# A third projection joins the two that run while the normed input appears, and the gates' weights get narrow buffers

### What is the reference?

```python
hdn = rms_norm(x, norm_g[i]) * (1.0 + scale[:, None, :]) + shift[:, None, :]   # scale, shift from silu(c) @ ada_w
...
proj = h @ w_in
qkv, z, b_lin, a_lin = jnp.split(proj, [GDN_CONV_W, GDN_CONV_W + GDN_V_W, GDN_CONV_W + GDN_V_W + nh], axis=-1)
qkv = jax.nn.silu(causal_depthwise_conv(qkv, conv_w)).astype(f32)
q, k, v = jnp.split(qkv, [GDN_QK_W, 2 * GDN_QK_W], axis=-1)
...
q = jnp.repeat(l2norm(q.reshape(bsz, t, GDN_QK_HEADS, dh)), rep, axis=2) * (dh ** -0.5)
k = jnp.repeat(l2norm(k.reshape(bsz, t, GDN_QK_HEADS, dh)), rep, axis=2)
...
beta = jax.nn.sigmoid(b_lin.astype(f32))
g = -jnp.exp(a_log.astype(f32)) * jax.nn.softplus(a_lin.astype(f32) + dt_bias.astype(f32))
```

### Which lines change?

The gates' weights come as a tile of 48 columns into `wg_raw`, `wg_hi` and `wg_lo`. The key projection (J = 2) joins `first_pieces`: in each of the last four steps two of its pieces run behind the gates' and the query's. Its weights are the third load, issued among the modulation's; ScalarE makes their high part and GpSimd their low part. It accumulates in the banks `p_turn` and `p_pre`. In iteration 0 of the plan 48 slices instead of 32 stand ahead of `gcols`, and fewer stand between the steps behind it. The scratch memory for DMAs of the program is set to 1024.

```diff
@@ stage_norm, sync
                 if k == 1:
                     first_weights(1)
+                elif k == RING + 1:
+                    first_weights(2)
             constants()
-            next_weights()
@@ stage_norm, scalar
                 nc.scalar.activation(h_hi[:, k, :], h[:, k % 3, :], ACT.Copy).then_inc(hi_done, 1)
+                if k == RING:
+                    third_weights()
@@ plan
     if i == 0:
-        send(2 * 2 * KD)
+        send(3 * 2 * KD)
         out.extend([("gcols",), ("bcast", 0)])
-        send(14)
+        send(8)
         out.append(("edge", 0))
         for b in range(4):
             for what in ("decay", "dexp"):
                 out.append((what, 0, b))
-                send(2)
+                send(1)
         send(len(slices))
@@ stage_deltanet
         def job_bank(J, h):
-            return (p_mone, p_mtwo)[h] if J == 1 else p_job[h]
+            if J in (1, 2):
+                return (p_mone, p_mtwo)[h] if J == 1 else (p_turn, p_pre)[h][:]
+            return p_job[h]
@@ sync, load
-                    sp.dma_start(w_raw[:], io["w1"][J]).then_inc(w_in, 16)
+                    dst, src = (w_raw[:], io["w1"][J - 1]) if J else (wg_raw[:], io["wg1"])
+                    sp.dma_start(dst, src).then_inc(w_in, 16)
@@ gpsimd
+                pool.wait_ge(w_hi_done, 3)
+                nc.gpsimd.tensor_tensor(w_lo[:, 0, :], w_raw[:], w_hi[:, 0, :].bitcast(F32), ALU.subtract
+                                        ).then_inc(w_lo_done, 1)
@@ scalar
+                def third_weights():
+                    act.wait_ge(w_in, 48)
+                    nc.scalar.activation(w_hi[:, 0, :], w_raw[:], ACT.Copy).then_inc(w_hi_done, 1)
@@ tensor
-                    if k == 0 and J >= 2:
-                        pe.wait_ge(evac_done, 2 * (J - 1) + h + 1 if J > 2 else h + 1)
+                    if k == 0 and J > 3:
+                        pe.wait_ge(evac_done, 2 * (J - 1) + h + 1)
+                    elif k == 0 and J == 3:
+                        pe.wait_ge(evac_done, h + 1)
...
+                def gate_piece(h, k):
+                    if h == 0 and k == 0:
+                        pe.wait_ge(w_lo_done, 1)
+                    cut = slice(h * HALF, (h + 1) * HALF)
+                    bank = p_job[h][0:GATES, :]
+                    nc.tensor.matmul(bank, wg_hi[:, k, :], h_hi[:, k, cut], start=(k == 0), stop=False)
+                    nc.tensor.matmul(bank, wg_hi[:, k, :], h_lo[:, k, cut], start=False, stop=False)
+                    last = nc.tensor.matmul(bank, wg_lo[:, k, :], h_hi[:, k, cut], start=False, stop=(k == KD - 1))
+                    if k == KD - 1:
+                        last.then_inc(half_done, 1)
+
                 def first_pieces(k):
-                    for J in range(2):
-                        for h in range(2):
-                            piece(J, h, k)
+                    for h in range(2):
+                        gate_piece(h, k)
+                    for h in range(2):
+                        piece(1, h, k)
+                    if k >= KD // 2:
+                        for q in range(2):
+                            for h in range(2):
+                                piece(2, h, 2 * k - KD + q)
...
                         elif s[0] == "gcols":
                             pe.wait_ge(g_dve, 11)
                             pe.wait_ge(g_act, 5)
+                            pe.wait_ge(evac_done, 5)
@@ vector
                 def split(J):
                     dve.wait_ge(w_in, 16 * (J + 1))
-                    if J >= 2:
+                    if J >= 3:
                         dve.wait_ge(half_done, 2 * (J - 1))
-                    nc.vector.tensor_copy(w_hi[:, J % 2, :], w_raw[:]).then_inc(w_hi_done, 1)
+                    raw, hi, lo = (w_raw[:], w_hi[:, J % 2, :], w_lo[:, J % 2, :]) if J else (wg_raw[:], wg_hi[:], wg_lo[:])
+                    nc.vector.tensor_copy(hi, raw).then_inc(w_hi_done, 1)
...
-                split(2)
@@ kernel
-    nc = bacc.Bacc("TRN2", target_bir_lowering=False, num_devices=1)
+    nc = bacc.Bacc("TRN2", target_bir_lowering=False, num_devices=1, dynamic_dma_scratch_size=1024)
```

More of the change, by code:

```diff
@@ L35 @@
 EPS = 1e-6
+GATES = 48
 QK_HEADS = 8
@@ L104, in stage_norm, with sync @@
         lo_done = sem("a_lo_done")
-        def sync(sp, first_weights, next_weights, constants):
+        def sync(sp, first_weights, constants):
             sp.dma_start(cond[:], io["c"].broadcast_to([P, D])).then_inc(cond_in, 16)
@@ L120, in sync, with scalar @@
                     first_weights(1)
+                elif k == RING + 1:
+                    first_weights(2)
             constants()
-            next_weights()
-        def scalar(act):
+        def scalar(act, third_weights):
             act.wait_ge(cond_in, 16)
@@ L371, in stage_deltanet @@
         w_raw, w_hi, w_lo, tri, conv_w, adt = (keep[n] for n in ("w_raw", "w_hi", "w_lo", "tri", "conv_w", "adt"))
+        wg_raw, wg_hi, wg_lo = keep["wg_raw"], keep["wg_hi"], keep["wg_lo"]
         pre = sb("pre", [P, 2, TAPS - 1 + T])
@@ L502, in constants @@
                         sp.dma_start(dst, src).then_inc(cst, 16)
-                norm["sync"](sp, load, lambda: load(2), constants)
+                norm["sync"](sp, load, constants)
                 for i in range(N_IT):
@@ L632, in evac @@
                     act.wait_ge(half_done, 2 * J + h + 1)
+                    if J == 0:
+                        nc.scalar.activation(pre[0:GATES, 0, TAPS - 1 + h * HALF:TAPS - 1 + (h + 1) * HALF],
+                                             p_job[h][0:GATES, :], ACT.Copy).then_inc(evac_done, 1)
+                        return
                     nc.scalar.activation(pre[:, J % 2, TAPS - 1 + h * HALF:TAPS - 1 + (h + 1) * HALF], job_bank(J, h)[:],
                                          func).then_inc(evac_done, 1)
-                norm["scalar"](act)
+                def third_weights():
+                    act.wait_ge(w_in, 48)
+                    nc.scalar.activation(w_hi[:, 0, :], w_raw[:], ACT.Copy).then_inc(w_hi_done, 1)
+                norm["scalar"](act, third_weights)
                 def first_tap(i, j):
@@ L810, in _ @@
                         if s[0] == "slice":
-                            if job(i, s[1]) > 1:
+                            if job(i, s[1]) > 2:
                                 piece(job(i, s[1]), s[2], s[3])
@@ L824, in _ @@
                                 pe.wait_ge(nln, m)
+                            else:
+                                pe.wait_ge(evac_done, 6)
                             if i >= 1:
@@ L939, in split @@
                     dve.wait_ge(w_in, 16 * (J + 1))
-                    if J >= 2:
+                    if J >= 3:
                         dve.wait_ge(half_done, 2 * (J - 1))
-                    nc.vector.tensor_copy(w_hi[:, J % 2, :], w_raw[:]).then_inc(w_hi_done, 1)
+                    raw, hi, lo = (w_raw[:], w_hi[:, J % 2, :], w_lo[:, J % 2, :]) if J else (wg_raw[:], wg_hi[:], wg_lo[:])
+                    nc.vector.tensor_copy(hi, raw).then_inc(w_hi_done, 1)
                     dve.wait_ge(w_hi_done, J + 1)
-                    nc.vector.tensor_tensor(w_lo[:, J % 2, :], w_raw[:], w_hi[:, J % 2, :].bitcast(F32),
-                                            ALU.subtract).then_inc(w_lo_done, 1)
+                    nc.vector.tensor_tensor(lo, raw, hi.bitcast(F32), ALU.subtract).then_inc(w_lo_done, 1)
                 norm["vector"](dve, split)
@@ L2675, in _layout @@
     qk, vw = QK_HEADS * DH, V_HEADS * DH
-    first = [[(0, 2 * qk + 2 * vw, 16), (32, 2 * qk + 2 * vw + 16, 16)]]
-    conv = []
+    gates = [[(0, 2 * qk + 2 * vw, 16), (32, 2 * qk + 2 * vw + 16, 16)]]
+    first, conv = [], []
     for g in range(QK_HEADS + 1):
@@ L2705, in _layout @@
         "w1": _tiles(a["gdn_w_in"][0], first),
+        "wg1": _tiles(a["gdn_w_in"][0], gates, GATES)[0].reshape(P, KD, GATES),
         "conv_w": np.stack([np.stack([cw[:, c:c + P].transpose() for c in own], axis=1) for own in conv], axis=1),
@@ L2743, in build @@
             for name, shape, dt in (("w_raw", [P, KD * P], F32), ("w_hi", [P, 2, KD * P], F32R),
-                                    ("w_lo", [P, 2, KD * P], F32R), ("tri", [P, P], F32),
+                                    ("w_lo", [P, 2, KD * P], F32R), ("wg_raw", [P, KD, GATES], F32),
+                                    ("wg_hi", [P, KD, GATES], F32R), ("wg_lo", [P, KD, GATES], F32R), ("tri", [P, P], F32),
                                     ("conv_w", [P, QK_HEADS, 4, TAPS], F32), ("adt", [P, 3], F32)):
```

### What did one profiled run look like?

One profiled execution on the slowest core, in us unless ns is written; L12 is line 12 of the kernel. 1 busy time (PEld: TensorE's weight loads), 2 busy tenths in 40 slices (PEclk: granted clock), 3 DMA queues, 4 the chain that ended last, 5 costly groups with the idle time before them and its releaser, 6 DMA issues. The chain is left out here.

```text
span 2120.4 us, 29425 instructions
## 1 busy us (share of the span) xinstructions
PE 2001.6 (94%) x11256; PEld 1610.3 (76%) x11256; DVE 1271.7 (60%) x2415; ACT 855.6 (40%) x1376; POOL 136.8 (6%) x114
## 2 busy tenths in 40 slices
PE   5989999999999999969998999999998999999998
PEld 2667878888887878757776877777776678888877
DVE  7776878796869687659445545345353345733543
ACT  5644353544445353169213243434443337700221
POOL 0020202111120202000000000000000000000000
PEclk8999999999999999989999999999999999999999
DMA  7222323232324233458113211211212116211242
GB/s 282 82 75 69 105 72 103 68 96 75 109 64 118 69 106 108 132 187 280 46 44 125 75 60 40 70 61 50 90 30 80 60 62 227 80 50 50 80 119 80
DMA packets 128971, 200.27 MB, mean 94 GB/s; under 512 B 56596, under 2 KB 88084, under 8 KB 127808
## 3 DMA queue, kind: packets, MB, share of 16 engines
q1 hardware_dynamic: 128832, 198.39, 29.4%
HBM read 156.22 MB, written 42.11 MB: 94 GB/s over the span
## 5 line engine op out<-in xcount | busy, mean ns | idle before, releaser
L795 PE MATMUL p_job<-h_hi,w_hi 128*128 128x512 f32 x768 | 322.0, 419 | 18.0 <-DVE h_lo L185 16.5
L797 PE MATMUL p_job<-h_hi,w_lo 128*128 128x512 f32 x768 | 302.4, 394 | 0.0
L796 PE MATMUL p_job<-h_lo,w_hi 128*128 128x512 f32 x768 | 302.2, 393 | 0.0
L1691 PE MATMUL m_job<-h_hi,m_hi 128*128 128x512 f32 x576 | 251.2, 436 | 5.0 <-issue 4.2
L1693 PE MATMUL m_job<-h_hi,m_lo 128*128 128x512 f32 x576 | 229.3, 398 | 0.0
L1692 PE MATMUL m_job<-h_lo,m_hi 128*128 128x512 f32 x576 | 227.8, 396 | 0.0
L795 PEld LDWEIGHTS p_job<-h_hi,w_hi 128*128 128x128 f32 x768 | 145.6, 190 | 59.8 <-issue 16.4
L796 PEld LDWEIGHTS p_job<-h_lo,w_hi 128*128 128x128 f32 x768 | 146.0, 190 | 35.1 <-issue 7.9
L797 PEld LDWEIGHTS p_job<-h_hi,w_lo 128*128 128x128 f32 x768 | 145.8, 190 | 31.4
L1691 PEld LDWEIGHTS m_job<-h_hi,m_hi 128*128 128x128 f32 x576 | 109.8, 191 | 50.6 <-issue 31.2
L633 ACT ACTIVATE pre<-p_job 128x512 f32<-128x512 f32 x96 | 56.8, 592 | 178.3 <-PE p_job L797 176.7
(11 more groups left out here) (395 smaller groups left out, 4164.5 us busy)
## 6 DMA issues: line engine op xcount, KB each, us to landing
w_raw<-in_w SPq DMA_DIRECT2D x49, 512.0 KB
m_raw<-in_w SPq DMA_DIRECT2D x49, 512.0 KB, 3.7
rows<-grows SPq DMA_DIRECT2D x32, 512.0 KB, 6.5
ada<-in_ada_w SPq DMA_DIRECT2D x8, 1024.0 KB, 5.3
z_scr<-pre SPq DMA_DIRECT2D x16, 512.0 KB, 2.6
o_scr<-oT SPq DMA_DIRECT2D x64, 128.0 KB, 1.8
ob<-o_scr SPq DMA_DIRECT2D x16, 512.0 KB, 4.8
zb<-z_scr SPq DMA_DIRECT2D x16, 512.0 KB, 4.6
```

What stands on the lines that cost most here:

```text
L795: nc.tensor.matmul(bank, hi, h_hi[:, k, cut], start=(k == 0), stop=False)
L796: nc.tensor.matmul(bank, hi, h_lo[:, k, cut], start=False, stop=False)
L797: last = nc.tensor.matmul(bank, lo, h_hi[:, k, cut], start=False, stop=(k == KD - 1))
L1691: nc.tensor.matmul(bank, hi, h_hi[:, k, cut], start=(k == 0), stop=False)
```

### How long did it take before?

| | before |
|---|---|
| time, median of 3 runs | 2123.89 us (2121.3 to 2125.42) |
| span of the profiled execution | 2120.4 us |
| TensorE matmuls busy | 2001.6 us (94%) |
| VectorE busy | 1271.7 us (60%) |
| ScalarE busy | 855.6 us (40%) |
| GpSimd busy | 136.8 us (6%) |

### What was predicted before the run?

TensorE was taken as the limit overall (busy 94%), but the first gram's start as setting the end here. Gram 2 to 3 us earlier, plus 0.3, perhaps less 0.5: 2123.9 - 3 = 2121 us, 8 in 10 between 2114 and 2128.

### What happened to the run time?

About level: a run takes 0.36% more time than it did.

The changed kernel takes 2130.91 us (median of 10 runs, 2127.49 to 2133.87), the kernel before, run beside it, 2122.6 us (10 runs, 2119.56 to 2127.48). The ratio is 1.0036, 95% interval 1.0027 to 1.0046: the change makes the kernel slower by 5.7 to 9.8 us.

What follows compares the result with a forecast made beforehand.

Steps and rivals of the forecast that it cites:

- the key projection would run beside the input and finish early: TensorE, normed-input stage: 48 key matmuls (11 us) move into the last four steps; stage ends near 75 us, before 81.
- the gates' last piece would be 2 us late: TensorE, end of the normed-input stage: steps need 5.5 us against a 4.8 us rhythm, last gate piece some 2 us later.
- GpSimd's new subtraction: GpSimd beside the normed input: it may take 0.5 us back by slowing VectorE.
- the next projection, the first value head's, would start only after some 10 us of idle: TensorE after the key projection: weights split on VectorE only behind the gates' scans, start near 84.7 us.
- the lateness of the gates' rows would mostly hide: Rows leave near 91, return near 103 instead of 95.2 us; later decays let key's norms pass first on ScalarE.
- The way to a slower time that the prediction named: Four decay blocks start 8 us later, push back key's last norm; gram 5 us later, 2129 us; slower: 0.19.
- the split of weights ahead of the first gram would be shorter: Ahead of the first gram: split no longer meets GpSimd's clears; with earlier key's norms, gram 2 to 3 us earlier.
- the narrow split would give 0.3 us: Split of the gates' weights, now a narrow tile: 0.3 us more gain.
- The sum: Whole kernel: first gram 2 to 3 us earlier, narrow split 0.3, less 0.5 for GpSimd; 2123.9 - 3 = 2121 us.

### Why was the prediction wrong?

The change runs the key projection in TensorE's idle time while the normed input appears, and shifts the plan of the first iteration to match. It was forecast to be 3 us faster (2114 to 2128 us); it is slower, by 1.0036 in the ratio (1.0027 to 1.0046), 2130.91 against 2122.6 us.

**The main cause.** TensorE did not need the time that was given to it; the chain that begins with the last piece of the gates' projection did (evacuation of its bank by ScalarE, scans, the way of the gates' rows through memory, decays, gram products). The change lengthens that chain twice. The key's matmuls stand ahead of the gates' last piece: from the start of the last piece of the input's low part to the gates' evacuation it takes 7.1 us and not 4.2, and with the key's pieces put behind the gates' and the query's it takes 4.1 us again and 3.4 us come back by the end of the delta net. And the new plan puts the gates' columns behind one more projection, so that the decays begin at 111.60 and not at 95.23 us; with the plan as before the change alone 2.4 us come back. Both undone together give back 5.5 of the 5.8 to 6.3 us by which the delta net grew against two traces of the kernel before, and the kernel takes 2125.5 us, a ratio of 1.0014 (1.0004 to 1.0023) in place of 1.0036. An unchanged copy of the kernel before read 1.0009 (1.0000 to 1.0018).

**That the key projection would run beside the input and finish early: right.** Expected near 75 us, ended near 76 us, at the 0.23 us per matmul and 5.5 us per step that were read.

**That the gates' last piece would be 2 us late: mis-sized.** It started 4.2 us late (70.54 for 66.38 us), and the gates' evacuation 4.1 us late (71.48 for 67.34 us). TensorE's backlog is 2.9 us of these. The forecast held 5.5 us of matmuls for a step against a rhythm of 4.8 us, but the last piece of the input comes only 2.5 us behind the one before it (its low parts start at 61.90 and 64.38 us), so the 24 matmuls ahead of it hold it up by 3 us at one stroke. The other 1.2 us are the input's own lateness: GpSimd's new subtraction (the low part of the key's weights), priced at 0.5 us, held one VectorE instruction for 2.31 us in place of 0.15, less an earlier start of the stage. This mattered little by itself: with the subtraction made on VectorE the hold was gone, counted from VectorE's first instruction on the modulation the evacuation came 0.3 us earlier, and the time did not fall (2135.03 us, ratio 1.0049, 1.0036 to 1.0061).

**That the next projection, the first value head's, would start only after some 10 us of idle: right.** It waited 10.53 us, to 86.69 us (84.7 was forecast).

**That the lateness of the gates' rows would mostly hide, since the key's norms would pass ahead of the decays on ScalarE: this is the step that failed.** The rows left for memory at 92.53 us, as forecast (near 91). But only the first of the key's two norms passed ahead of the decays. The second stands behind three decay exponentials in ScalarE's fixed order, each waiting for GpSimd, and ran at 122.27 us although its squares were made at 110.51 us. Before the change it stood behind all four exponentials and ran at 114.80 us, because they began so much earlier. So the first gram came at 128.03 us and not 2 to 3 us before 120.78. The way to a slower time that the prediction named (the decays push the key's last norm back, the gram starts 5 us later, 2129 us) is what happened, at 7.25 us; it had been given less weight than no change at all. The rows' return was also the wrong thing to time: VectorE took them up at 111.60 us without waiting for them, when its own queue reached them, because the gates' columns and a value head's convolution had moved ahead of them.

**That the split of weights ahead of the first gram would be shorter: half right.** Its cast no longer ran beside GpSimd's clears (0.63 us for 2.44), but its subtraction now ran beside GpSimd's mask of the last decay (2.17 us for 1.23). From the last norm's product on the keys to the first gram it took 4.3 us and not 4.5, so this gave 0.2 us.

**Nor is the order of that norm the whole of it.** With the norm put ahead of the decays the first gram came 4.8 us earlier, and yet the kernel took 2134.29 us (ratio 1.0052, 1.0036 to 1.0068). The decays came later still (115.79 us), and GpSimd's product for the queries fell on three convolution taps of VectorE, 8.04 us in place of 3.92.

**That the narrow split would give 0.3 us: not to be seen at the end.** The narrow buffers alone read 1.0015 (1.0003 to 1.0026) with the delta net's last cast where it was (865.20 for 865.15 us). The smaller scratch memory costs nothing that can be seen: 0.9998 (0.9989 to 1.0007).

**The sum.** Its terms (2 to 3 us, and 0.3, less 0.5) add up to 1.8 to 2.8 us, and 3 was taken. Against a miss of some 11 us in the other direction this is small.

### What carries over to other kernels?

Idle time of an engine is worth filling only if what follows waits for that engine. Here it waited for a chain that starts with the smallest product of the stage, and the filling was put in front of it: order filler behind the piece that a chain waits for. Even so ordered, and with the old plan, it made nothing faster here (2125.5 us, ratio 1.0014). When every queue has a fixed order, a step that moves later takes along all that stands behind it in each queue, so for each move ask what now stands behind it on ScalarE and GpSimd and not only when its data arrive. A second trace of the unchanged kernel belongs to every comparison of a few microseconds.

### What did the runs show of the hardware?

Beside a GpSimd subtraction of 3.36 us a VectorE instruction on 128x1 elements took 2.31 us, and three convolution taps on VectorE beside a GpSimd product of 5.01 us took 8.04 us in place of 3.92. The Trainium skill, "SBUF — State Buffer", section "SBUF: two separate sides", says that a VectorE instruction with two inputs in SBUF and a GpSimd one that reads SBUF need the same pair of ports, and that whichever starts first has it for the whole instruction while the other fully blocks. By that rule the trace agrees: the held instruction is released when GpSimd's ends, at 47.34 us, and the VectorE product that started 0.07 us ahead of GpSimd's was not slowed (1.23 us).

Behind its wait of 10.53 us, from 87.28 us on, TensorE's matmuls stand 0.43 us apart, and later 0.23 us. The stretches of TensorE in the changed kernel (length, busy, count, granted clock, share of the DMA engines, GB/s) give the granted clock:

```profile
66.00:72.00 6.00, 6.00 (x28) 1.00 0.00 0
...
80.00:90.00 10.00, 3.31 (x8) 0.50 0.17 53
90.00:100.00 10.00, 10.00 (x38) 0.91 0.49 135
```

0.50 is the lower of its two levels, 1.2 GHz, shown where TensorE came out of the wait; 1.00, 2.4 GHz, stands where it had worked without a break since 49 us. Two traces of the same kernel differed by 3.6 us in span, and almost all of that arose behind 865 us.
